# Two of nine modulation units placed inside the attention, seven spread over ten matrix units

### Which function is being tuned?

```python
def adaln(cond, w, b):
    return jnp.split(jax.nn.silu(cond) @ w + b, 6, axis=-1)
...
    for l in range(DEPTH):
        sh1, sc1, g1, sh2, sc2, g2 = adaln(c[:, None, :], mod_w[l], mod_b[l])
        ...
        if l % 2 == 0:
            pl = modulate(x, norm_mix_g[l], sh1, sc1) @ w_in
            ...
            mix_l = jnp.concatenate([latent_attention(q_l, k_l, v_l, k_c, v_c),
                                     short_conv_mixer(pl[..., KV_HI:], ev_conv_w[e])], axis=-1)
            x = x + g1 * (mix_l @ ev_w_out[e])
        else:
            y = hyena_mixer(modulate(x, norm_mix_g[l], sh1, sc1), ...)
            x = x + g1 * (y @ od_w_out[o])
        x = x + g2 * ffn(modulate(x, norm_ffn_g[l], sh2, sc2), ffn_w1[l], ffn_w2[l])
```

### What was edited?

`share(n, units, mods)` gives unit n of `units` its equal part of `mods * 8` tiles. Modulation units 3 and 4 are loaded through the two narrow buffers and multiplied in the attention: one tile in each of steps 0 to 3, two in each even step from 4 on, ahead of the low part of a head. Units 5 to 11 (56 tiles) go over all ten matrix units, five or six each. Their first four loads are issued once all heads are done. The loops over these units, of SyncE and VectorE, become straight code.

```diff
+MU_ATTN = 3
+MU_MIX = 5
...
-            def conv_unit(j, n, old=None):
-                unit(j * 3 + (U_CONV + n), ev_w_in, 0, j * 512 + (KV_HI + (2 * CONV_W, 0, CONV_W)[n]),
-                     mods(j * 3 + (3 + n)), mods(j * 3 + (2 + n)), old=old)
+            def mix_mods(n):
+                return mods(MU_MIX, share(n, 10, 7)) if n >= 0 else ()
...
                 if kg < 2:
                     mod_tiles(mods(2)[2 * kg + 4:2 * kg + 6], EARLY)
+            mod_tiles(mods(MU_ATTN) + mods(MU_ATTN + 1), NARROW)
+            sp.wait_ge(o_full, N_Q)
+            sp.wait_ge(m_steps, MU_MIX * 8)
+            mod_tiles(mix_mods(0)[0:4], WIDE)
+            for n in range(1, 10):
+                if n < 6:
+                    w, col = ev_w_in, n // 3 * 512 + (KV_HI + (2 * CONV_W, 0, CONV_W)[n % 3])
                 else:
-                    if kg == 3:
-                        sp.wait_ge(o_full, N_Q)
-                    mod_tiles(mods(3)[2 * kg - 4:2 * kg - 2], WIDE)
-            conv_unit(0, 1)
-            conv_unit(0, 2)
-            for n in range(3):
-                conv_unit(1, n)
-            with sp.Fori(0, 3) as m:
-                unit(m + U_EVOUT, ev_w_out, 0, m * 512, mods(m + 9), mods(m + 8))
-            unit(U_EVOUT + 3, ev_w_out, 0, 3 * 512, (), mods(11))
+                    w, col = ev_w_out, n * 512 - 3072
+                unit(U_CONV + n, w, 0, col, mix_mods(n), mix_mods(n - 1))
...
-            mlp_mods(0, U_F0, 0, 0, MU_F0, 5, ())
+            mlp_mods(0, U_F0, 0, 0, MU_F0, 5, mix_mods(9))
...
                 if i % 2 == 0 and i >= 4:
+                    mod_tiles([(MU_ATTN + n // 8, n % 8) for n in (i, i + 1)], NARROW)
                     head_low((i - 4) // 2)
+                elif i < 4:
+                    mod_tiles([(MU_ATTN, i)], NARROW)
...
-            with own.loop(2, 16) as j:
-                body(j * 3 + U_CONV, lambda: gate_c(j), None, j * 3 + 3)
-                body(j * 3 + (U_CONV + 1), lambda: sums(j * 3 + (U_CONV + 1)), lambda: conv_u(j), j * 3 + 4)
-                body(j * 3 + (U_CONV + 2), lambda: sums(j * 3 + (U_CONV + 2)), lambda: gate_b(j), j * 3 + 5)
+            for j in range(2):
+                u, t = j * 3 + U_CONV, [share(j * 3 + n, 10, 7) for n in range(3)]
+                body(u, lambda: gate_c(j), None, MU_MIX, t[0])
+                body(u + 1, lambda: sums(u + 1), lambda: conv_u(j), MU_MIX, t[1])
+                body(u + 2, lambda: sums(u + 2), lambda: gate_b(j), MU_MIX, t[2])
...
-            with own.loop(3, 0) as m:
-                body(m + U_EVOUT, lambda: residual(m + U_EVOUT, m, 32), lambda: x_squares(m, m * 4 + 35), m + 9)
-            body(U_EVOUT + 3, lambda: residual(U_EVOUT + 3, 3, 32), lambda: x_squares(3, 47))
+            for m in range(4):
+                body(m + U_EVOUT, lambda: residual(m + U_EVOUT, m, 32), lambda: x_squares(m, m * 4 + 35),
+                     MU_MIX, share(m + 6, 10, 7))
```

### What did one profiled run look like?

How to read it: one execution, slowest core, us unless ns; L and a number is a source line. 1 busy time by engine, 2 the same in 40 slices (tenths; PEclk the granted TensorE clock), 3 DMA queues, 4 the chain that set the end, 5 groups by cost and what they waited for, 6 DMA issues and landing times.

```text
span 2562.6 us, 48561 instructions
## 1 busy us (share of the span) xinstructions
PE 2429.1 (95%) x19008; PEld 2309.6 (90%) x19008; DVE 1813.6 (71%) x2651; ACT 958.6 (37%) x959; POOL 0.2 (0%) x4
## 2 busy tenths in 40 slices
PE   6799799999999999999998999999899999999997
PEld 2279499988999999999998999999899999999997
DVE  3557679978877877877877877875877655555555
ACT  4433333334333333433433223233433433333333
POOL 0000000000000000000000000000000000000000
PEclk7899999999999999999998999999899999999998
DMA  9886089986887887887875565556587555555552
GB/s 354 295 309 246 1 312 344 332 306 216 302 299 252 298 301 266 303 299 260 304 265 178 207 232 196 208 200 215 195 273 259 179 186 186 180 180 180 181 183 95
DMA packets 266037, 613.67 MB, mean 239 GB/s; under 512 B 12208, under 2 KB 12336, under 8 KB 265456
## 3 DMA queue, kind: packets, MB, share of 16 engines
q1 hardware_dynamic: 260992, 602.08, 68.0%
q10 hardware_dynamic: 4912, 9.77, 1.1%
HBM read 605.51 MB, written 6.29 MB: 239 GB/s over the span
## 4 chain that ended last, share of the span: by engine, by line
PE 84%; DVE 8%; issue 3%; DMA 3%; ACT 2%; DVEq 0%; SPq 0%; ACTq 0%
PE acc L526 77%; PE aux L581 1%; DMA w_raw<-mod_first 1%; PE aux L745 1%; DMA w_raw<-od_w_in 1%; DVE w_lo L799 1%; PE aux L523 1%; ACT w_hi L1265 1%; DVE m_raw L807 1%; PE acc L592 1%; PE acc L707 1%; PE aux L765 1%; DVE sq_sum L873 1%; DVE scr L807 1%; DVE x L882 0%
## 5 line engine op out<-in xcount | busy, mean ns | idle before, releaser
L799 DVE TENSOR_TENSOR w_lo<-w_raw,w_hi 128x2048 fp32r<-128x2048 f32 x372 | 851.4, 2290 | 479.9 <-ACT w_hi L1265 462.1
L1265 ACT ACTIVATE w_hi<-w_raw 128x2048 fp32r<-128x2048 f32 x372 | 712.2, 1916 | 1240.2 <-PE acc L526 1178.1
L526 PE MATMUL acc<-act_a,w_hi 128*128 128x256 f32 x6784 | 879.4, 286 | 31.9 <-DVE act_a L920 14.5
L526 PEld LDWEIGHTS acc<-act_a,w_hi 128*128 128x128 f32 x6784 | 849.6, 194 | 38.7 <-issue 28.9
L526 PE MATMUL acc<-act_b,w_hi 128*128 128x256 f32 x5120 | 641.8, 283 | 3.6 <-DVE summed L839 2.4
L526 PEld LDWEIGHTS acc<-act_b,w_hi 128*128 128x128 f32 x5120 | 625.9, 192 | 5.7 <-DVE summed L839 2.6
L526 PE MATMUL acc<-act_a,w_lo 128*128 128x256 f32 x3392 | 451.4, 284 | 0.0
L526 PEld LDWEIGHTS acc<-act_a,w_lo 128*128 128x128 f32 x3392 | 429.4, 193 | 0.0
L526 PE MATMUL acc<-act_b,w_lo 128*128 128x256 f32 x2560 | 333.2, 283 | 0.0
L526 PEld LDWEIGHTS acc<-act_b,w_lo 128*128 128x128 f32 x2560 | 318.7, 192 | 0.0
L807 DVE SCALAR_TENSOR_TENSOR m_raw<-m_raw,wide 128x1024 f32<-128x1024 f32 x176 | 212.1, 1219 | 13.6 <-issue 13.6
(11 more groups left out here) (138 smaller groups left out, 894.9 us busy)
## 6 DMA issues: line engine op xcount, KB each, us to landing
w_raw<-ffn_w SPq DMA_DIRECT2D x256, 1024.0 KB, 6.6
m_raw<-mod_rest SPq DMA_DIRECT2D x176, 512.0 KB, 5.5
scr<-mod_rest SPq DMA_DIRECT2D x144, 512.0 KB, 6.0
w_raw<-od_w_in SPq DMA_DIRECT2D x48, 1024.0 KB, 7.9
w_raw<-ev_w_in SPq DMA_DIRECT2D x36, 1024.0 KB, 8.8
w_raw<-mod_first SPq DMA_DIRECT2D x32, 1024.0 KB, 9.4
w_raw<-ev_w_out SPq DMA_DIRECT2D x16, 1024.0 KB, 9.4
w_raw<-od_w_out SPq DMA_DIRECT2D x16, 1024.0 KB, 5.2
```

The costliest lines, as they stand in the source:

```text
L526: mm = pe.matmul(acc[ft][:, 0:n], w, rhs[:, k, a:a + n], start=start, stop=stop)
L799: TT(w_lo[:, kg % 2, :], w_raw[:, kg, :], w_hi[:, kg % 2, :].bitcast(F32), ALU.subtract)\
L1265: return act.activation(out_, in_, func, **kw)
```

### How fast was the old version?

| | us |
|---|---|
| median of 3 runs | 2571.33 |
| lowest, highest | 2569.68, 2575.71 |
| profiled execution, its own time | 2564.43 |
| its span in the profile | 2562.6 |
| TensorE busy | 2429.1 (95%) |
| VectorE busy | 1813.6 (71%) |
| ScalarE busy | 958.6 (37%) |

### What happened to the run time?

New time over old: 0.997, so close to no change.

| | kernel before | changed kernel |
|---|---|---|
| first timing: median, lowest to highest, us | 2571.55, 2569.29 to 2577.26 (12 runs) | 2564.37, 2558.32 to 2570.67 (12 runs) |
| ratio, 95% interval | | 0.997, 0.996 to 0.9981 |
| profiled execution, its own time, us | 2564.43 | 2563.76 |
| its span, us | 2562.6 | 2562.0 |

The change makes the kernel 7.2 us faster, by 0.3%. The two profiled executions differ by only 0.7 us. The reader has to know this before comparing the traces: the profiled execution of the kernel before ended earlier than all its timed ones. So the traces are compared by stretches whose work is the same, not by their spans.

A forecast was written before the change was run, and what follows sets the result against it. It took no engine as full in the attention and TensorE as the limit in the ten units, except where VectorE empties banks late. +5.2 and -5.5 us sum to -0.3 us, rounded to no change: 2571 us, between 2565 and 2577.

The forecast's parts named there:

- +5.2 us in the attention: Attention: first four products 4.9 us less 0.4 to 0.8 hidden, load waits 1 us, closing additions 0.3 us; +5.2 us.
- -5.5 us in the ten matrix units: Ten matrix units: most of 53 missing matmuls come back, 6.3 us less a small rest; -5.5 us.
- VectorE empties the banks late in the ten units, and TensorE gets that time back: Ten matrix units: weight split and eight products make VectorE late, two waits of 2.6 us; fewer products recover most lost matmuls.
- The reference of 209: Ten matrix units: 209 matmuls in 25 us taken as TensorE's limit, against 176 and 189 in two other stretches.
- The lighter loads change nothing in the ten units: Ten matrix units: TensorE isn't held by the loads, so lighter loads change nothing else there.
- Twelve products go in pairs into the 3.0 us wait of a head at next to no cost: Attention heads: pairs of 2.4 us fit VectorE's 3.0 us wait per head, costing next to nothing.
- the 1 us allowed for: Attention start: with only two buffers the third to sixth products wait for their loads, about 1 us altogether.
- the forecast -0.3 us: Whole kernel: sum of +5.2 us in the attention and -5.5 us in the ten units, rounded to no change.

### Why was the prediction wrong?

The prediction was no change, 2571 us between 2565 and 2577 us, as the sum of +5.2 us in the attention and -5.5 us in the ten matrix units. The kernel came out at 2564.4 us, 7.2 us faster (ratio 0.997, 0.996 to 0.9981; in a second timing 0.9969, 0.9957 to 0.9981).

**The main cause.** TensorE cannot start a unit before VectorE has copied out the banks, its accumulators. In the kernel before, VectorE is full from one unit's bank copies to the next one's where the convolution's element-wise work falls, and so the copies come late. Its timeline between the copies of the second and the third unit's banks (first and last row; one of the eight products is shown) has no idle time but 0.4 us:

```profile
376.62 1.41 DVE L839 COPY summed<-acc 128x256 f32<-128x256 f32 x4
377.94 2.28 DVE L799 TENSOR_TENSOR w_lo<-w_raw,w_hi 128x2048 fp32r<-128x2048 f32 x1
380.14 1.43 DVE L1114 TENSOR_TENSOR summed<-summed,scr 128x256 f32<-128x256 f32 x4
381.75 1.14 DVE L1096 TENSOR_SCALAR scr<-summed,vec 128x256 f32<-128x256 f32 x4 [0.18 <-DVE summed L1114]
382.81 3.25 DVE L1103 SCALAR_TENSOR_TENSOR scr<-summed,vec,scr 128x256 f32<-128x256 f32 x8
385.97 1.22 DVE L807 SCALAR_TENSOR_TENSOR m_raw<-m_raw,wide 128x1024 f32<-128x1024 f32 x1
...
402.29 1.08 DVE L839 COPY summed<-acc 128x256 f32<-128x256 f32 x3
```

That is 25.7 us, eight products of 1.22 us among them, against the 23.0 us that TensorE needs for a unit (four blocks of 5.76 us). The ten units shrank from 244.4 to 235.7 us once they held five or six products each. Cutting only the products' width in the kernel before, with all loads and loops kept, gave the same: 235.4 us for the ten units and 2562.6 us in all against 2570.7 us. So late banks by VectorE's load are shown as the cause; load traffic and the straight code are ruled out as the main one. The Trainium skill, "Perfetto Trace Analysis", section "Optimization Strategies", advises for a matmul engine that waits for other engines to optimize those that block the critical path; this case agrees, with 8.7 us back in the ten units.

**Point by point.**

- *VectorE empties the banks late in the ten units, and TensorE gets that time back.* Right, as the run with narrow products shows.
- *Of that, -5.5 us.* This is the step that failed: it is -8.7 us. The term was counted from the matmuls missing in two windows, 176 and 189 against 209 in a third, which is 6.3 us, and 0.8 us of that was held back. By the starts of the blocks against their 5.76 us, the two waits cost 5.2 us and the slow matmuls behind one of them 1.5 us, and all of it came back. Outside the two windows three starts in the output projection cost 0.5 us each and small stalls at four other starts 0.8 us; the sum had neither. That makes 9.0 us; the wait for the norm's sums at the end grew by 0.4 us. The reference of 209 was also short of the full rate of 211, as its window held a unit's start with a stall of 0.2 us.
- *The lighter loads change nothing in the ten units.* Right: with 397 to 399 GB/s TensorE did 211 matmuls in 25 us.
- *Twelve products go in pairs into the 3.0 us wait of a head at next to no cost.* Right in the main: heads follow each other every 6.08 us before and after, and the idle time ahead of a head's low part fell from 2.89 to 0.61 us. Only the second head takes 6.46 in place of 6.07 us, with a wait of 0.59 us for a load.
- *The attention grows by 5.2 us.* It went from 87.7 and 87.1 us to 91.4 and 90.6 us, by 3.6 us on average, but this number mixes two things. The way from the first score maximum to the first head's low part grew by 4.7 us in one trace and 3.1 us in the other, and the second head by 0.4 us: 5.1 and 3.5 us, so the forecast's size is met in the first trace. There 1.5 us were given back at the seventh head, which came 5.6 us behind the sixth at the full granted clock, in place of 7.1 us at 0.77 to 0.80 in the kernel before; in the second trace the clock fell as before (0.57 in a window of 4 us) and the head took 7.3 us. The clock was not in the forecast. The loads came later than the 1 us allowed for: VectorE waited 2.9 and 1.7 us for them. With the products cut to 64 columns the opening was still 1.8 us longer than before, so late loads have a part in it beside the products' time.

**What stays open.** Of the 6.9 us between the forecast -0.3 us and the measured -7.2 us, 3.2 us lie in the ten units and 1.6 us in the attention. The touched stretches give -8.7 + 3.6 = -5.1 us, and the timings -7.2 and -7.0 us, with intervals that reach up to about -4.9 us. The other 2 us appear in no stretch that was changed; the stretches around vary by more than that from trace to trace, so the traces can't place them. Why the clock fell at the seventh head in one trace of the changed kernel and not in the other is open too.

**What the parts were worth.** Spreading all nine modulation units over the ten matrix units, with none in the attention, took 2562.5 us against 2570.7 us (0.9964, 0.9951 to 0.9976), which is not slower than the whole change. Placing two units in the attention but leaving eight products beside each of the first seven matrix units took 2568.7 us (0.999, 0.998 to 1.0001), no clear gain. By the traces, placing two of them in the attention on top of the spreading frees another 2.1 us in the ten units (237.8 to 235.7) and costs 3.6 us in the attention. So the gain comes with the even spreading. Both of these kernels have the straight code in place of the loops as well. It is not needed for the gain, as the run that kept the loops and cut the products' width shows, but it can have a share: with it and eight products a unit, VectorE's way from copies to copies took 25.4 in place of 25.7 us, and small stalls went, up to about 2 us in all. It was not run alone.

### What carries over to other kernels?

Where an engine is late only in the units with most side work, compare its chain from one hand-over to the next (here 25.7 us) with the time of the unit that it feeds (23.0 us): taking off one product of 1.22 us there, with straight code in place of the loops, brought 6.6 of the 8.7 us that were to be had. Count lost time against the rate of a stretch known to have no stall, and look at every unit's start, since a stall of half a microsecond hides in a window that reads as fully busy. When a trace ends earlier than all timed executions, compare stretches of the same work, and take the trace twice. Look inside a stretch too: an attention of 87.2 us in place of 87.7 us was an opening that took 1.8 us longer and a head that took 1.5 us less at a higher clock.

### What did the runs show of the hardware?

The clock behind a wait is not given by the wait's length. In both traces of the kernel before, the wait of 2.38 us at the fourth unit's start was followed by a granted clock of 0.76 and 0.75 in a window of 4 us (between the levels of 1.2 and 2.4 GHz) and a block of 5.59 us in place of 4.10 us. An equal wait, at the seventh unit's start, kept 1.00, as did waits of 2.06 us in the run with two modulation units in the attention and eight products beside each of the first seven matrix units. The windows are of the kernel before:

```profile
402.00:406.00 4.00, 3.24 (x20) 3.24 (x21) 3.82 (x8) 0.00 (x0) 0.00 (x0) 0.76 1.03 395
...
476.00:480.00 4.00, 3.61 (x30) 3.61 (x31) 4.00 (x7) 0.00 (x0) 0.00 (x0) 1.00 1.05 410
```

Matmuls that are fed in time don't mind the loads: 211 in 25 us at 292 GB/s and at 399 GB/s. The 2290 ns of the weight split agree with the Trainium skill, "VectorE: DVE Perf Modes", section "The TRN2 errata — SBUF-src ops pay a fixed extra latency per instruction", which gives 2291 ns for an fp32 add of two tensors with 2048 elements; the split is a subtraction.

Up to the first transposes in front of the attention, where the engines do the same work in all kernels, the traces took from 242.8 to 249.7 us. That is about as much as the whole effect of the change.
